# First attention: values two steps behind the transposes, a third buffer for P and P^T, exponentials ahead of the copy of P^T

### Which function is being tuned?

```python
def block(i):                       # nsa_attention, 128 queries
    ...
    p_c = masked_softmax(s_c, cmp_end[None, :] <= t[:, None])
    o_c = jnp.einsum('bghqc,bcgd->bqghd', p_c.astype(vcc.dtype), vcc)
    ...
    p_s = masked_softmax(s_s, m_s).reshape(b, G, HPG, Q_BLOCK, topk, SEL_BLOCK)
    o_s = jnp.einsum('bghqnr,bgqnrd->bqghd', p_s.astype(vg.dtype), vg)
    ...
    p_w = masked_softmax(s_w, m_w)
    o_w = jnp.einsum('bghqk,bkgd->bqghd', p_w.astype(vwb.dtype), vwb)
    o = gb[..., 0:1] * o_c + gb[..., 1:2] * o_s + gb[..., 2:3] * o_w

def block(i):                       # mla_attention
    sc = (jnp.einsum('bqhd,bkhd->bhqk', qn, k_nope)
          + jnp.einsum('bqhd,bkd->bhqk', qr, k_r)) * scale
    p = masked_softmax(sc, kpos[None, :] <= t[:, None])
    o = jnp.einsum('bhqk,bkhd->bqhd', p.astype(v.dtype), v)
```

### Which lines change?

In TensorE's loop the values of an item are done four steps after its scores instead of three; the transposes stay two steps after. P and P^T each get a third buffer, laid over free space, and the small tiles of the compressed branch move to make room. In ScalarE's loop the exponentials of item m come ahead of the copy of P^T of item m-2 instead of behind it, and the copy of a finished group's output comes one step later. In VectorE's loop the scaling of item m-1 comes ahead of the copy of P^T of item m-2 instead of behind it. The work itself is the same.

```diff
+        prob3 = sb("prob3", [P, 2, CAUSAL], F32, B_AT + 5 * KB)
+        probT3 = sb("probT3", [P, 2, CAUSAL], F32, B_AT + 28 * KB)
+        p_of = lambda p: prob[:, p % 3 - 1] if p % 3 else prob3
+        pT_of = lambda p: probT[:, p % 3 - 1] if p % 3 else probT3
...
-        DEPTH = 3
+        MID, DEPTH = 2, 4
...
@@ TensorE, loop over the steps (deep = DEPTH)
                     if ms[0] <= m - deep:
                         end_of(m - deep)
-                    if ms[0] <= m - deep + 1 <= ms[-1]:
-                        middle_of(m - deep + 1)
+                    if ms[0] <= m - MID <= ms[-1]:
+                        middle_of(m - MID)
                     fill(FILL.get(m, 0))
...
@@ ScalarE, loop over the steps; front_of holds the exponentials, the body is the old one
-                back = DEPTH - 1
+                back = MID
                 for m in range(calls[0][0], calls[0][-1] + 1 + back):
                     fill_step(m)
                     if m - DEPTH in calls[0] and group_end(m - DEPTH):
                         o_out(m - DEPTH)
-                    if m - back in calls[0] and items[m - back]["kind"] == "attn":
...
-                        act.wait_ge(pt_done, items[m - back]["n"] + 1)
-                        nc.scalar.activation(probT[:, p % 2, 0, :], tb[0][:, 0:len(BLOCKS[f]) * P],
-                                             ACT.Copy).then_inc(pts_done, 1)
...
+                    if m in calls[0]:
+                        front_of(m)
+                    probs_of(m - back)
...
@@ VectorE, loop over the steps
-                    for step, k in ((middle_of, m - deep + 1), (scale_of, m - 1)):
+                    for step, k in ((scale_of, m - 1), (middle_of, m - MID)):
```

More of the change, by code:

```diff
@@ L321, in build @@
         rtmp2 = nc.alloc_sbuf_tensor_at("rtmp2", [P, 4, HEADS * ROPE // 2], F32, offset=base + B_AT + 28 * KB)
-        pc_s = nc.alloc_sbuf_tensor_at("pc_s", [P, TT, HPG, NC], F32, offset=base + B_AT + 4 * KB)
-        pc = nc.alloc_sbuf_tensor_at("pc", [P, TT, HPG, 32], F32, offset=base + B_AT + 5 * KB)
-        pcT = nc.alloc_sbuf_tensor_at("pcT", [P, TT, P], F32, offset=base + B_AT + 6 * KB)
+        pc_s = sc("pc_s", [TT, HPG, NC])
+        pc = nc.alloc_sbuf_tensor_at("pc", [P, TT, HPG, 32], F32, offset=base + B_AT + 4 * KB)
+        pcT = nc.alloc_sbuf_tensor_at("pcT", [P, TT, P], F32, offset=base + B_AT + 31 * KB)
         grows = nc.alloc_sbuf_tensor_at("grows", [P, P], F32, offset=base + P_AT + 4 * KB)
@@ L961, in middle_of @@
                                 last = nc.tensor.transpose(tb[0][:, n * COLS + b * P:n * COLS + (b + 1) * P],
-                                                           prob[:, p % 2, n, b * P:(b + 1) * P], ident)
+                                                           p_of(p)[:, n, b * P:(b + 1) * P], ident)
                         last.then_inc(pt_done, 1)
@@ L996, in end_of @@
                                 last = nc.tensor.matmul(o[n * DV:(n + 1) * DV, tk * P:SEQ], value_of(it, hd, tk),
-                                                        probT[:, p % 2, n, 2 * tk * P:(2 + tk) * P],
+                                                        pT_of(p)[:, n, 2 * tk * P:(2 + tk) * P],
                                                         start=first and tk == 0, stop=it["br"] != 1 and tk == 1,
@@ L1543, in o_rounded, with front_of @@
                 last.then_inc(o_hi, 1)
+            def front_of(m):
+                it = items[m]
+                s = acc[bank(m)]
+                f = it.get("fam")
+                if it["kind"] == "prep":
+                    n = 2 * SEQ if (f, it["what"]) == ("nsa", "k") else 4 * SEQ
+                    d = DHEAD[f]
+                    scale = d ** -0.5 if it["what"] == "q" else 1.0
+                    k0 = 0
+                    if (f, it["what"]) == ("nsa", "k"):
+                        k0 = KS_AT
+                        if it["g"] == 0:
+                            act.wait_ge(cmp_end, 1)
+                        nc.scalar.activation(kT[0:d, it["slot"], KC_AT:KS_AT],
+                                             kccT[:, it["g"] * NC:(it["g"] + 1) * NC], ACT.Copy)
+                    act.wait_ge(front, fronts(m))
+                    nc.scalar.activation((qT if it["what"] == "q" else kT)[0:d, it["slot"], k0:k0 + n],
+                                         s[0:d, 0:n], ACT.Copy, scale=scale).then_inc(prep_done, 1)
+                elif it["kind"] == "cmp":
+                    act.wait_ge(cmp_sub, it["n"] + 1)
+                    nc.scalar.activation(pc_s[:, :, :, :], pc_s[:, :, :, :], ACT.Exp).then_inc(cmp_exp, 1)
+                elif it["kind"] == "attn":
+                    act.wait_ge(max_done, it["n"] + 1)
+                    p = it["p"]
+                    for n in range(2):
+                        for t in range(TT):
+                            bs = [b for b, (tq, _) in enumerate(BLOCKS[f]) if tq == t]
+                            at, end = bs[0] * P, (bs[-1] + 1) * P
+                            c0, c1 = score_cols(it, t)
+                            last = nc.scalar.activation(
+                                p_of(p)[:, n, at:end], s[:, n * COLS + c0:n * COLS + c1], ACT.Exp,
+                                bias=negmax[:, p % 2, n * TT + t:n * TT + t + 1],
+                                accum_out=sums[:, p % 4, n * TT + t:n * TT + t + 1])
+                    last.then_inc(exp_done, 1)
@@ L1545, in attend, with probs_of @@
+            def probs_of(m):
+                if m in calls[0] and items[m]["kind"] == "attn":
+                    f, p = items[m]["fam"], items[m]["p"]
+                    act.wait_ge(pt_done, items[m]["n"] + 1)
+                    nc.scalar.activation(pT_of(p)[:, 0, :], tb[0][:, 0:len(BLOCKS[f]) * P],
+                                         ACT.Copy).then_inc(pts_done, 1)
             def attend():
-                back = DEPTH - 1
+                back = MID
                 for m in range(calls[0][0], calls[0][-1] + 1 + back):
@@ L1551, in attend @@
                         o_out(m - DEPTH)
-                    if m - back in calls[0] and items[m - back]["kind"] == "attn":
-                        f, p = items[m - back]["fam"], items[m - back]["p"]
-                        act.wait_ge(pt_done, items[m - back]["n"] + 1)
-                        nc.scalar.activation(probT[:, p % 2, 0, :], tb[0][:, 0:len(BLOCKS[f]) * P],
-                                             ACT.Copy).then_inc(pts_done, 1)
-                    if m not in calls[0]:
-                        continue
@@ L1560, in attend @@
[L1560 to L1592, removed]
@@ L2126, in scale_of @@
                 for t in range(TT):
-                    x = prob[:, p % 2, :, t * P:(2 * t + 1) * P]
+                    x = p_of(p)[:, :, t * P:(2 * t + 1) * P]
                     last = V.tensor_tensor(x, x, r[:, :, t:t + 1].to_broadcast([P, 2, (t + 1) * P]), ALU.mult)
@@ L2135, in middle_of @@
                     dve.wait_ge(pt_done, it["n"] + 1)
-                    V.tensor_copy(probT[:, p % 2, 1, :], tb[0][:, COLS:COLS + len(BLOCKS[f]) * P]).then_inc(ptv_done, 1)
+                    V.tensor_copy(pT_of(p)[:, 1, :], tb[0][:, COLS:COLS + len(BLOCKS[f]) * P]).then_inc(ptv_done, 1)
                 elif it["kind"] == "cmp":
@@ L2166, in attend @@
                 ms = calls[0]
-                deep = DEPTH
-                for m in range(ms[0], ms[-1] + 1 + deep):
+                for m in range(ms[0], ms[-1] + 1 + MID):
                     if m <= ms[-1]:
                         front_of(m)
-                    for step, k in ((middle_of, m - deep + 1), (scale_of, m - 1)):
+                    for step, k in ((scale_of, m - 1), (middle_of, m - MID)):
                         if k in ms:
```

### Where does the old version spend its time?

The page is one execution under the profiler, slowest core; times in us unless marked ns, Lnnn a source line. Parts: engine busy times, 40 slices in busy tenths (PEclk is TensorE's granted clock), DMA queues, the critical chain, the costliest instruction groups (busy, mean ns, idle before and its releaser), DMA issues.

```text
span 2786.3 us, 30416 instructions
## 1 busy us (share of the span) xinstructions
PE 2771.9 (99%) x13185; PEld 2308.9 (83%) x13185; DVE 1496.8 (54%) x1215; ACT 1229.0 (44%) x1293; POOL 14.8 (1%) x28
## 2 busy tenths in 40 slices
PE   9999999999999999999999999999999999999999
PEld 7888778888888888888888888888888888888887
DVE  5455764455465445455455684665555455544555
ACT  5335664345554343343444544444433333333453
POOL 0000000000000000000000000000000000000000
PEclk9999999999999999999999999999999999999999
DMA  7745036555455565555556654545655555566555
GB/s 235 218 146 165 31 118 204 192 192 200 166 181 186 193 195 182 196 183 194 186 192 205 201 182 152 180 160 182 215 187 194 189 189 187 192 195 196 172 183 174
DMA packets 256437, 508.15 MB, mean 182 GB/s; under 512 B 8162, under 2 KB 18992, under 8 KB 255408
## 3 DMA queue, kind: packets, MB, share of 16 engines
q1 hardware_dynamic: 254112, 495.61, 54.2%
q0 software_dynamic: 2016, 10.36, 1.1%
q10 hardware_dynamic: 176, 0.23, 0.0%
HBM read 504.08 MB, written 2.10 MB: 182 GB/s over the span
## 4 chain that ended last, share of the span: by engine, by line
PE 98%; DVE 1%; ACT 1%; issue 0%; DVEq 0%; ACTq 0%
PE acc L679 30%; PE acc L680 30%; PE acc L684 30%; PE tb L665 2%; PE acc L945 1%; ACT prob L1588 1%; PE tb L996 0%; PE tb L961 0%; DVE negmax L2071 0%; PE acc L887 0%; PE acc L884 0%; PE acc L886 0%; PE tb L1163 0%; PE tb L809 0%; PE acc L924 0%; PE acc L897 0%
## 5 line engine op out<-in xcount | busy, mean ns | idle before, releaser
L1838 DVE TENSOR_TENSOR wlo<-raw,whi 128x2048 fp32r<-128x2048 f32 (+1 forms) x465 | 1063.9, 2289 | 862.1 <-ACT whi L1345 861.2
L1345 ACT ACTIVATE whi<-raw 128x2048 fp32r<-128x2048 f32 (+1 forms) x465 | 889.3, 1914 | 982.7 <-PE acc L684 777.1
L679 PE MATMUL acc<-whi,ahi 128*128 128x512 f32 (+1 forms) x1968 | 767.0, 391 | 0.4 <-DVE alo L1930 0.4
L680 PE MATMUL acc<-whi,alo 128*128 128x512 f32 (+1 forms) x1968 | 761.6, 388 | 0.0
L679 PE MATMUL acc<-whi,bhi 128*128 128x512 f32 x1528 | 596.8, 391 | 0.0
L680 PE MATMUL acc<-whi,blo 128*128 128x512 f32 x1528 | 594.6, 389 | 0.0
L684 PE MATMUL acc<-wlo,ahi 128*128 128x512 f32 (+1 forms) x1968 | 484.1, 387 | 0.0
L679 PEld LDWEIGHTS acc<-whi,ahi 128*128 128x128 f32 x1968 | 370.3, 188 | 75.1 <-DVE wlo L1927 0.9
L680 PEld LDWEIGHTS acc<-whi,alo 128*128 128x128 f32 x1968 | 370.4, 188 | 73.9
L684 PEld LDWEIGHTS acc<-wlo,ahi 128*128 128x128 f32 x1968 | 367.2, 188 | 75.4
L684 PE MATMUL acc<-wlo,bhi 128*128 128x512 f32 x1528 | 377.8, 389 | 0.0
(11 more groups left out here) (339 smaller groups left out, 1559.3 us busy)
## 6 DMA issues: line engine op xcount, KB each, us to landing
raw<-in_w_ff SPq DMA_DIRECT2D x128, 1024.0 KB, 5.2
raw<-in_w_in SPq DMA_DIRECT2D x119, 1024.0 KB, 5.1
raw<-in_w_gate SPq DMA_DIRECT2D x44, 1024.0 KB, 5.1
raw<-in_w_up SPq DMA_DIRECT2D x44, 1024.0 KB, 5.1
raw<-in_w_down SPq DMA_DIRECT2D x44, 1024.0 KB, 5.0
raw<-in_w_out SPq DMA_DIRECT2D x16, 1024.0 KB, 5.2
raw<-in_w_o SPq DMA_DIRECT2D x16, 1024.0 KB, 5.1
raw<-in_w_ple_gate SPq DMA_DIRECT2D x16, 1024.0 KB, 5.0
```

What stands on the lines that cost most here:

```text
L679: nc.tensor.matmul(out_(t), hi[:, kt, tt(t)], whi[:, slot, wc(k)], start=first and k == 0, stop=False)
L680: nc.tensor.matmul(out_(t), lo[:, kt, tt(t)], whi[:, slot, wc(k)], start=False, stop=False)
L1345: nc.scalar.activation(whi[:, g % SPLIT, 0:n_], raw[:, g % RAW, 0:n_], ACT.Copy).then_inc(w_hi, 1)
L1838: V.tensor_tensor(wlo[:, g % SPLIT, 0:n_], raw[:, g % RAW, 0:n_], whi[:, g % SPLIT, 0:n_].bitcast(F32), ALU.subtract).then_inc(w_lo, 1)
```

### How long did it take before?

| | |
|---|---|
| time, median of 3 | 2789.37 us |
| profiled execution, its own time | 2788.05 us |
| its span | 2786.3 us |
| TensorE matmul busy (PE) | 2771.9 us (99%) |
| TensorE weight loads busy (PEld) | 2308.9 us (83%) |
| VectorE busy (DVE) | 1496.8 us (54%) |
| ScalarE busy (ACT) | 1229.0 us (44%) |
| chain of work that ended last | PE 98%, DVE 1%, ACT 1% |
| granted TensorE clock, mean | 0.999 |

### Faster or slower?

The kernel needs nearly the same time, 0.17% more.

The kernel became slower: 2793.54 us (median of 20 runs, 2792.14 to 2796.00) against 2789.03 us before (median of 20 runs beside them, 2787.69 to 2790.33). The ratio is 1.0017, with a 95% interval of 1.0011 to 1.0023; the medians differ by 4.5 us.

What follows compares the result with a forecast made beforehand. The prediction took TensorE to bound the kernel: of 6.3 to 8.3 us of waits and tails in the first attention, 4.5 us would be gained after part reappeared at the transposes, giving 2784.9 us, range 2781.5 to 2788.2 us.

Steps and rivals of the forecast that it cites:

- the class that got a chance of 0.62: Whole kernel: time within 0.2% of the kernel before; faster by over 0.2% got 0.34, slower 0.04.
- TensorE bounds the stage: First attention, about 120 us: TensorE busy 123.25 of 130 us, VectorE 94.43, ScalarE 86.39; 6.75 us left.
- what the stage gains or loses reaches the end: After the first attention: TensorE is full there, so the 4.5 us gain reaches the end, giving 2784.9 us.
- the 3.6 us which the values wait: Value matmuls: waits of 3.0 us for VectorE's copy of P^T and 0.6 for ScalarE's, taken nearly away.
- the earlier exponentials free the masks' bank for most of 2.2 us: Mask matmuls: exponentials end some 0.5 us plus the copy's wait earlier, taking most of their 2.2 us wait.
- the earlier scaling serves the 0.5 us at the transposes: Transposes of P: scaling ahead of VectorE's copy serves their 0.5 us wait for the scaled P.
- the price of the copy behind the exponentials: Transposes of P: the copy stands behind four exponentials of 421 ns, so part of the waits should reappear there.
- 6.3 and the 4.5 us counted: First attention: 6.3 us of TensorE waits by name, of which, with the tails, 4.5 us were counted as gained.
- 8.3: First attention: upper end of the recoverable time, 6.3 us of waits plus perhaps 2 us of drained matmul tails.
- The slower case that the prediction named: Transposes: late copies and ScalarE's wait stall them 0.4 us in each of 24 steps, 2794.5 us; slower got 0.04.

### Why was the prediction wrong?

The prediction was 2784.9 us (2781.5 to 2788.2); the kernel took 2793.54 us. The main cause is that ScalarE's copy of P^T, put behind the exponentials, comes late in the four places where the transposes of the compressed branch wait for it: TensorE idles 6.4 us there, and twice its granted clock falls to half afterwards. With the copy ahead of the exponentials in those four places alone the kernel took 2788.32 us, 5.2 us less than the changed kernel and level with the kernel before (2789.0 us). The outcome, 0.17% slower, lies in the class that got a chance of 0.62, within 0.2%; but the range ended at 2788.2 us, so range and chances did not fit each other.

That TensorE bounds the stage, and that what the stage gains or loses reaches the end, was right: 5.9 us more in the stage, 6.0 us more in the span of the profiled executions.

That one more step between transposes and values removes the 3.6 us which the values wait was right as well: no value product waits for a copy any longer. But it was booked as a gain. All transposes share one pair of PSUM banks, and the kernel lets the next ones start only when both copies of the last ones are out, however many buffers P and P^T have. In the kernel with the copy put back in the four places TensorE still waits 6.5 us, against 6.6 us before the change; 4.3 us of it lie at transposes of either kind, 2.9 us for VectorE's copies and 1.4 us for one of ScalarE's that is still late. Most of the wait moved from the values to the transposes. The Trainium skill, "PSUM — Partial Sum Buffer", section "PSUM bank collisions raise a hardware error", asks to guard PSUM by bank and quadrant (more simply by bank), not by address; no run here takes such a guard away or gives the transposes a second pair of banks.

That the earlier exponentials free the masks' bank for most of 2.2 us failed: 1.9 us are left. They are issued earlier, but they wait for their maxima: 29.6 us in all, against 9.8 us before; behind the first compressed branch they begin at 284.03 us, against 283.83 us before. What the order does save is a wait that the fourth step itself brings: with the values four steps behind and ScalarE's copy first in every step, the masks wait 4.8 us and the kernel takes 2792.17 us. That the earlier scaling serves the 0.5 us at the transposes was right: none waits for the scaled P any longer, and with VectorE's order alone put back the kernel took 2795.57 us.

The step that failed most is the price of the copy behind the exponentials, taken as a part of the waits that comes back at the transposes of P, within the 1.8 us between 6.3 and the 4.5 us counted (3.8 us from 8.3). At those transposes 1.4 us did come back, in one place; the 6.4 us at the transposes of the compressed branch were not seen. In ScalarE's queue the copy stands behind the exponentials' wait as well as behind their work. Behind the first compressed branch its data were there at 281.2 us, ScalarE sat idle 2.76 us for a maximum, and the copy began at 285.63 us; before the change it began at 281.56 us. And the place was missed: with the values four steps behind, no values stand between the scores and the transposes of the compressed branch, so TensorE reaches them 0.87 us earlier (the length of a value group) and meets the whole delay. The slower case that the prediction named, 0.4 us in each of 24 steps, came close in time (2794.5 us), but by luck: it is 4 steps and one at the end, not 24, and in two of them more than 2 us.

The clock was left out. After waits of 2.75 and 2.18 us the granted clock was 0.72 over the next 6 us in both places; eight prep transposes took 1.91 and 1.68 us instead of 1.03, eight value matmuls 1.43 and 1.55 instead of 0.87. That is 2.8 us over these four groups. With matmuls that add zeros in the two waits the clock stayed at 1.00; the stage was 3.1 us shorter in the trace and the kernel 1.4 us faster by the medians. The Trainium skill, "TensorE: Matmul & The Clock Gate", Part 1, gives 1.2 GHz for an idle and 2.4 GHz for a busy engine; the trace agrees on the two levels, with 0.50 granted from 288 to 290 us, behind the idle time, and 1.00 from 292 us on.

The rows add up: TensorE's waits went from 6.6 to 10.0 us, plus 2.8 us by the clock, 6.2 us against the 5.9 us that the stage grew.

The parts do not add up, since each changes what the others cost. The depth alone, with both orders as before, took 2793.52 us: an mla step became a ring of copy, exponentials, scores, values and transposes of 5.5 us, where it had taken 4.6 to 4.7 us, and the masks waited 5.8 us over the stage. The orders without the depth took 2811.0 us, with 21.0 us of waits of the values for the late copy. With both, the masks wait 1.9 us and the values not at all, but the compressed branch pays. That the same loss arises by the depth alone in another way is a coincidence of sizes; the copy put back in the four places shows which of the two is at work in the changed kernel.

### What carries over to other kernels?

Before an instruction is put behind another in an engine's queue, ask what that other one waits for, not only how long it works; a ready copy behind an exponential that waits for its maximum is as late as the maximum. A deeper pipeline can move a wait instead of taking it away: look for every other instruction that needs the late result or its buffer. Here the transposes needed the same PSUM banks, which were not doubled, and most of the wait went there; whether a second pair takes it away was not run. Look at the irregular steps of a loop first (here the four behind the compressed branch and the last ones, of 44 items), since there the work between two dependent steps is missing.

### What did the runs show of the hardware?

Idle time of TensorE cost more than itself: behind waits of 2.75 and 2.18 us the granted clock was 0.72 over the next 6 us, while with waits of up to 1.32 us, in the kernel with ScalarE's copy first everywhere, and up to 1.36 us, in the one with it first in the four places, it stayed at 1.00 through the stage. In the kernel with both orders and the values three steps behind, where the values wait 21.0 us in 18 places of at most 2.1 us, it also fell, to 0.67 from 305 to 310 us, 0.78 from 330 to 335 us and 0.77 from 350 to 355 us. With 22 and 18 matmuls that only add zeros in the two long waits it stayed at 1.00 in both stretches of 6 us behind them.
